# Inverse roots of the four stage norms: a GpSimd power and one Newton step on VectorE, in place of a bit seed and three steps on VectorE

### What does this kernel compute?

```python
def rms_norm(x, g):
    xf = x.astype(jnp.float32)
    y = xf * lax.rsqrt(jnp.mean(xf * xf, axis=-1, keepdims=True) + EPS)
    return (y * g.astype(jnp.float32)).astype(x.dtype)
...
    for layer in range(DEPTH):
        xn = rms_norm(h, mix_norm_g[layer])
        ...
        h = h + merged @ w_out[layer]
        xn = rms_norm(h, ffn_norm_g[layer])
        ...
    return rms_norm(h, final_norm_g)
```

### What was edited?

GpSimd raises sum + D x EPS to the power -0.5 for each tile, once VectorE has made that sum. VectorE makes the factor of one Newton step meanwhile, waits for the power, and applies the step, which also brings in the scale of the mean. The two tiles of a norm are handled one after the other in all four norms. The roots of the layer norms and of the final norm stay as they were.

```diff
+        minus_half = sb("minus_half", [P, 1])
...
+        root_made, sum_ready = sem("root_made"), sem("sum_ready")
...
+            def refine_root(order, n, i):
+
+                z, t, v = rms[:, i:i + 1], root[:, i, 3:4], root[:, i, 0:1]
+                dve.wait_ge(sumsq, 2 * n + i + 1)
+                dve.tensor_scalar(root[:, i, 1:2], small[:, i:i + 1], D * EPS, None, ALU.add).then_inc(sum_ready, 1)
+                order.mark(dve.tensor_scalar(v, small[:, i:i + 1], -16.0, -16.0 * D * EPS, ALU.mult, ALU.add))
+                dve.wait_ge(root_made, 2 * n + i + 1)
+                dve.wait_ge(order.sem, order.value())
+                order.link(dve.tensor_scalar(t, z, z, v, ALU.mult, ALU.mult))
+                order.link(dve.tensor_scalar(z, t, 48.0, z, ALU.add, ALU.mult))
+
             def norm_scale(n, between=None):
 
-                sums = [small[:, i:i + 1] for i in range(NT)]
-                ready = lambda i: dve.wait_ge(sumsq, 2 * n + i + 1)
-                for i in rsqrt_steps(order, sums, 1.0 / D, ready, apart=between is not None):
+                for i in range(NT):
+                    refine_root(order, n, i)
                     if n < 3:
                         dve.tensor_scalar(xn_tok[:, i, :], h[:, i, :], rms[:, i:i + 1], None, ALU.mult)\
                            .then_inc(xn_ready, 1)
...
+            def norm_root(n):
+
+                for i in range(NT):
+                    pool.wait_ge(sum_ready, 2 * n + i + 1)
+                    pool.tensor_tensor(rms[:, i:i + 1], root[:, i, 1:2], minus_half[:, :], ALU.pow)\
+                        .then_inc(root_made, 1)
+
+            order.link(pool.memset(minus_half[:, :], -0.5))
+            norm_root(0)
             pool.wait_ge(rel_in, 16)
...
             load_params(1)
+            norm_root(1)
+            norm_root(2)
             conv_taps(1)
...
             pool.tensor_copy(token, token_i.rearrange("p (i s) -> p i s", i=NT)).then_inc(route_const, 1)
+            norm_root(3)
             for i in range(NT):
                 pool.wait_ge(xg_ready, i + 1)
```

### What does the profiler show before the change?

How to read it: one execution, slowest core, us unless ns; L and a number is a source line. 1 busy time by engine, 2 the same in 40 slices (tenths; PEclk the granted TensorE clock), 3 DMA queues, 4 the chain that set the end, 5 groups by cost and what they waited for, 6 DMA issues and landing times.

```text
span 1701.7 us, 28115 instructions
## 1 busy us (share of the span) xinstructions
PE 1653.2 (97%) x9304; PEld 1438.6 (85%) x9304; DVE 1418.8 (83%) x1714; ACT 1166.9 (69%) x1470; POOL 163.9 (10%) x140
## 2 busy tenths in 40 slices
PE   7899999999998999999999999999999999999996
PEld 7889999999897999788888888888888888888885
DVE  6998766555699876699999998999999998989996
ACT  4676544444466754478878878878878878788784
POOL 1534000000043411000000000000000000000001
PEclk9999999999999999999999999999999999999998
DMA  9865656666575457499999999999999999999992
GB/s 292 204 177 146 200 160 186 185 185 185 148 182 154 136 164 219 129 347 384 368 352 381 367 344 388 368 344 382 368 355 376 368 357 376 357 371 368 356 371 94
DMA packets 318057, 476.10 MB, mean 280 GB/s; under 512 B 14832, under 2 KB 162320, under 8 KB 317984
## 3 DMA queue, kind: packets, MB, share of 16 engines
q1 hardware_dynamic: 314752, 464.58, 79.9%
q0 software_dynamic: 3232, 10.58, 2.1%
HBM read 472.61 MB, written 2.49 MB: 279 GB/s over the span
## 4 chain that ended last, share of the span: by engine, by line
PE 87%; DVE 8%; issue 2%; ACT 2%; DMA 1%; SPq 1%; DVEq 0%; ACTq 0%
PE bank L1190 27%; PE bank L1192 27%; PE bank L1191 27%; DVE wlo L684 2%; DVE cacc L793 2%; PE bank L1451 1%; ACT whi L400 1%; DMA raw<-in_w_in_dram 1%; PE bank L1427 1%; PE bank L1299 1%; PE bank L1319 0%; SPq L273 0%; DVE h L1021 0%; DVE root L715 0%; PE bank L1287 0%
## 5 line engine op out<-in xcount | busy, mean ns | idle before, releaser
L684 DVE TENSOR_TENSOR wlo<-raw,whi 128x1024 fp32r<-128x1024 f32 x882 | 1060.0, 1229 | 207.0 <-ACT whi L400 192.6
L400 ACT ACTIVATE whi<-raw 128x1024 fp32r<-128x1024 f32 x882 | 927.4, 1059 | 318.9 <-PE bank L1192 302.8
L1190 PE MATMUL bank<-whi,br_ab 128*128 128x512 f32 x968 | 383.2, 396 | 1.3 <-DVE br_ab L988 1.1
L1192 PE MATMUL bank<-whi,br_ab 128*128 128x512 f32 x968 | 378.1, 391 | 0.0
L1191 PE MATMUL bank<-wlo,br_ab 128*128 128x512 f32 x968 | 377.4, 390 | 0.0
L1190 PE MATMUL bank<-x_hi,whi 128*128 128x256 f32 x1056 | 302.9, 287 | 8.4 <-ACT stat L448 5.0
L1191 PE MATMUL bank<-x_lo,whi 128*128 128x256 f32 x1056 | 299.6, 284 | 0.0
L1192 PE MATMUL bank<-x_hi,wlo 128*128 128x256 f32 x1056 | 299.5, 284 | 0.0
L1192 PEld LDWEIGHTS bank<-whi,br_ab 128*128 128x128 f32 x968 | 182.1, 188 | 38.6
L1190 PEld LDWEIGHTS bank<-whi,br_ab 128*128 128x128 f32 x968 | 182.3, 188 | 37.4 <-issue 1.2
L1190 PEld LDWEIGHTS bank<-x_hi,whi 128*128 128x128 f32 x1056 | 203.2, 192 | 12.1 <-issue 9.3
(11 more groups left out here) (222 smaller groups left out, 1417.6 us busy)
## 6 DMA issues: line engine op xcount, KB each, us to landing
raw<-in_moe_w_gate_dram SPq DMA_DIRECT2D x224, 512.0 KB, 5.5
raw<-in_moe_w_up_dram SPq DMA_DIRECT2D x224, 512.0 KB, 6.0
raw<-in_moe_w_down_dram SPq DMA_DIRECT2D x224, 512.0 KB, 5.2
raw<-in_w_in_dram SPq DMA_DIRECT2D x104, 512.0 KB, 4.1
raw<-in_ffn_w_gate_dram SPq DMA_DIRECT2D x22, 512.0 KB, 3.9
raw<-in_ffn_w_up_dram SPq DMA_DIRECT2D x22, 512.0 KB, 3.8
raw<-in_ffn_w_down_dram SPq DMA_DIRECT2D x22, 512.0 KB, 3.6
raw<-in_w_out_dram SPq DMA_DIRECT2D x16, 512.0 KB, 4.2
```

What stands on the lines that cost most here:

```text
L400: act.activation(whi[:, u % SPLIT, :], raw[:, u % RAW, :], ACT.Copy).then_inc(hi_made, 1)
L684: dve.tensor_tensor(wlo[:, u % SPLIT, :], raw[:, u % RAW, :], whi[:, u % SPLIT, :], ALU.subtract).then_inc(lo_made, 1)
L1190: pe.matmul(out_ap, a[0], b[0], start=first, stop=False)
L1192: return pe.matmul(out_ap, a[1], b[0], start=False, stop=last)
```

### What were the times without the change?

| what | value |
|---|---|
| time, median of 3 runs | 1704.5 us (1704.44 to 1704.52) |
| profiled execution | 1703.41 us, its span 1701.7 us |
| TensorE matmul busy | 1653.2 us (97%) |
| VectorE busy | 1418.8 us (83%) |
| ScalarE busy | 1166.9 us (69%) |
| GpSimd busy | 163.9 us (10%) |
| chain that ended last, by engine | TensorE 87%, VectorE 8%, ScalarE 2%, issue 2%, DMA 1% |
| mean granted TensorE clock | 0.992 of full speed |

### What was predicted before the run?

VectorE's chain from the sum of squares to the scaled tile was taken to bound the kernel where the change acts, TensorE waiting. Norm 0 absorbed, norm 2 +1.05 and norms 1 and 3 +0.4 gave +1.5 us: 1706.0 us, range 1702.0 to 1713.5.

### Faster or slower?

The kernel needs nearly the same time, 0.21% less.

| | before | after |
|---|---|---|
| median | 1704.43 us (12 runs, 1703.39 to 1705.83) | 1700.89 us (12 runs, 1699.73 to 1701.65) |
| profiled execution, its span | 1703.41 us, 1701.7 us | 1700.5 us, 1698.8 us |
| VectorE busy | 1418.8 us | 1411.1 us |
| GpSimd busy | 163.9 us | 167.8 us |

The ratio is 0.9979, with a 95% interval of 0.9971 to 0.9986: 2.4 to 4.9 us faster. The forecast was 1706.0 us, slower by 1.5 us, with a range from 1702.0 us.

A forecast was written before the change was run, and what follows sets the result against it.

The forecast's parts named there:

- the price of the power, X = 1.26 us: GpSimd's time X for one 128x1 power, taken as likeliest 1.26 us from an addition of the same shape.
- break-even at 1.15 us: For one tile alone, the new chain of 0.9 + X equals the old 2.06 us at X = 1.15.
- 6X - 6.1 us: Cost of the whole change over norms 1, 2 and 3, as a function of the power's time X.
- faster by 0.2%: Faster side, chance 0.1: said to need X near 0.3 at every tile.
- the second tile at 0.19 us: Case of a second tile's power as short as the 128x4 cast: about 1 us faster instead.
- The fear of a slow power: Software power at X = 2.5 us: norms 1 and 3 lose 1.35 per chain, norm 2 3.5; +9 us, 1713.5 us.
- The formula of the chain: A tile's new chain at the norms: sum, two hand-overs, power and one Newton step, 0.9 + X us.
- The hand-overs of 0.1 us each: In each tile's chain, one hand-over to GpSimd and one back, 0.1 us each, an estimate.
- Six equal chains: Both tiles' chains of norms 1, 2 and 3 count on the path; norms 1 and 3 together +0.4 us.
- Norm 2 without its interleaving: Norm 2's tiles, no longer interleaved, take 5.0 us against 3.96: +1.05 us.
- Norm 0 off the path: Norm 0's delay is absorbed, as the chain of waits stands on the weight load from 9.82 for 13.42 us.
- Elsewhere nothing moves: Outside the norms no time changes: GpSimd is idle at the norms and its later-issued loads have slack.

### Why was the prediction wrong?

**The main cause of the result.** The change makes the root chains on the path shorter. A 128x1 power on GpSimd takes 0.55 to 0.58 us, so a tile's chain, from VectorE's first small operation to the scaling, takes 1.38 us where the bit seed and three steps took 2.06 us. Between the two traces the norms ahead of the dense feed-forward, the second mixing stage and the experts (norms 1, 2 and 3) lose 0.67, 0.55 and 0.99 us, 2.2 us of the 2.9 us between the profiled executions (the medians are 3.5 us apart, 2.4 to 4.9). With each power computed twice, which lengthens every chain by 0.6 us, the kernel took 1705.59 us and all of the gain was gone: in its trace these norms are 0.57 us longer in sum than in the kernel before, and its time was 0.8 us over that of the kernel before beside it (-0.9 to +2.2). With the power twice in norm 3 alone the kernel took 1702.26 us against 1700.89. The chains aren't all of it: a fall of TensorE's clock behind norm 3, told below, is in the trace before and not in the trace after, and makes 1.6 us there.

**The step that failed: the price of the power, X = 1.26 us.** The prediction had no row of a power and took an addition of the same shape, a single one in the loop over the experts, as the likeliest price. It had the 0.19 us cast beside it, and put break-even at 1.15 us, and then took the likeliest case on the wrong side of it. The power measured 0.56 us, 0.7 us less, times six chains. An addition of 128x512 on GpSimd takes 1.29 us in the same trace, so an addition of one column at 1.26 us can't be paid by its elements; that was a sign that the row carried something besides its arithmetic, and what it carries wasn't tested. The Trainium skill, "GPSIMD Engine Reference", section "Instruction dispatch", puts one step of an instruction's way, the dispatch inside GpSimd's cores, at one indirect call, tens of cycles. The power's 0.55 us in this trace has room for such a step, but no run here splits it.

**Figures that don't follow from its own sum.** The prediction gave the cost as about 6X - 6.1 us. By that, the whole change breaks even at X = 1.02 and not at the 1.15 of a lone tile; faster by 0.2% (3.4 us) needs X = 0.45 at every tile, not 0.3; and the second tile at 0.19 us makes it 1.7 us faster, not 1. The range began at 1702.0 us, which is X = 0.60 at every tile. So the cast's price at every tile (1699.5 us) lay outside it, and the measured 0.56 us too.

**The fear of a slow power** (2.5 us, +9 us) didn't come true: the raising to a power was cheaper than that addition.

**The formula of the chain held.** The prediction put a tile's chain at 0.9 us (VectorE's sum, two hand-overs and one Newton step) plus X. It measured 1.38 us with X = 0.56 (0.82 + X) and 2.01 with the power twice, X = 1.17 (0.84 + X). The hand-overs of 0.1 us each had no row behind them and were over-sized: GpSimd starts 0.23 us after the start of VectorE's 0.15 us sum, so 0.08 us after it, and VectorE goes on 0.04 us after the power. The sum 6X - 6.1 gives -2.7 us at 0.56, 1701.7 us: with the right X it gives the right sign, and a time 0.8 us over the measured median. That it comes so near is in part luck, as it has no term for the clock and counts 0.5 us more than the chains gained.

**Six equal chains were nearly right.** The prediction counted both tiles of norms 1, 2 and 3. In norms 1 and 3 the saving of tile 0 (2.05 us to 1.41 and 1.40, 0.65 us each) doesn't count in full, because VectorE then waits for the last matmul of the stage before. The timeline of VectorE in norm 1 after the change shows it:

```profile
250.56 0.75 DVE L754 TENSOR_SCALAR xn<-h,rms 128x1024 f32<-128x1024 f32 x1
252.09 1.29 DVE L780 TENSOR_TENSOR h<-bank,h 128x512 f32<-128x512 f32 x2 [0.78 <-PE bank L1204]
```

Norm 1 gains by tile 1 alone, 0.67 us; norm 3, where this wait is only 0.24 us, gains 0.99. The prediction counted these chains in full where they grow over the old 2.06 us. No run has a chain that long (2.01 us with the power twice), so this isn't shown.

**Norm 2 without its interleaving** was forecast at +1.05 us and gained 0.55 us. The interleaving is lost as foreseen, but two chains of 1.38 us and 0.66 us of scaling make 3.42 us, under 3.96. With the power twice, two chains of 2.01 us and the scaling make 4.68 us, and norm 2 was 0.70 us longer than in the kernel before: the form of that term was right.

**Norm 0 off the path held** as far as the traces tell. Tile 1 is scaled at 9.32 us instead of 9.91, but the stage then waits for weights. With the old norm 0 VectorE's part of the split that ends this wait starts at 24.36, 23.35, 24.63 or 23.36 us in four traces, with the new one at 23.34, 23.20 or 23.37 in three, and at 25.83 us with the powers computed twice. Two of the old one's four stand where the new ones do; a small effect of norm 0 by later or earlier loads isn't ruled out.

**"Elsewhere nothing moves" failed.** TensorE's clock moves between executions and kernels. In the kernel before it fell to 1.2 GHz for 3.4 us between 710 and 715 us in both traces, and this cost 1.6 us in the first expert (15.56 us against 13.99). It fell as well with the power in norms 0 to 2 alone and with all powers twice. It didn't fall with the change, with the power in norm 3 alone, with norm 3's power twice, or with eight more dummy matmuls in the kernel before. In the mixing stage it went the other way: the same kind of event at 515 to 523 us landed on work instead of an idle stretch and cost the changed kernel 0.83 us. The Trainium skill, "Advanced Engine Details and Errata", section "Clock Domains", notes that the PE array clock is gated to 1.2 GHz when idle. The traces agree in the mixing stage, where TensorE was idle from 514 us on and the clock fell, and not behind norm 3: there it was idle for 1.09 us ahead of the first expert both before, where the clock fell, and after the change, where it stayed, and with the power in norms 0 to 2 alone the clock fell at 702.5 us though TensorE was busy for at least 0.73 of every us from 699 on.

**What stays open** is what decides whether and where such a fall comes, and in what share of executions; each kernel but the one before has a single trace. The 2.2 us of the chains lie just under the interval of the gain (2.4 to 4.9 us), and three things on record bear on the rest.

- The parts don't add up well. The power in norm 3 alone gained 3.5 us (1701.29 us against 1704.83) and in norms 0 to 2 alone 2.5 us (1702.38), 6.0 in sum, while all four together gained 3.5. The norms themselves do add up in the traces (0.99 and 1.22 us). Each of these gains is known to 1.5 us or so either way, so this alone could be noise.
- What norm 2 gains may not last. In the three traces with the new norm 2 and single powers the mixing stage behind it took 230.5 to 230.7 us, in the four with the old one 229.9 to 230.3. Norm 2 and the stage together took 236.4 to 236.7 us with either norm, so no gain is left. With one trace to each kernel this can be chance.
- Of 54 executions of the kernel before beside these runs, 25 took over 1705 us, all with a mean granted clock of 0.990, and neither of its two traces (1703.41 and 1704.54 us) is one of these. The changed kernel's twelve all took under 1701.7 us, eleven of them at 0.991 or 0.992.

So the 2.2 us of the chains are shown, and how much of the other 1.3 us of the median is this clock is not. With the chains alone the median would have been about 1702.2 us, an estimate from 1704.43 - 2.21.

### What carries over to other kernels?

A chain of dependent one-column operations is paid by their number: ten small VectorE operations and their waits took 2.06 us, and four with a trip to an idle GpSimd and back took 1.38, though the trip left VectorE idle for 0.6 us. Before such a trade, look for the break-even price of the unknown operation; if it lies between two rows that might stand for it, the forecast should have both cases inside its range, and not a point on one of them. And where VectorE then waits for the last matmul anyway, as at tile 0 of norm 1, a shorter chain gives nothing.

### What did the runs show of the hardware that was not expected?

- A GpSimd power over 128x1 takes 548 to 582 ns in the changed kernel, also as the first one after 193 us of idling, while a 128x1 addition there takes 1257 to 1266 ns in the loop over the experts (seven in the trace before). A second power behind the first starts 0.63 to 0.66 us after it.
- A fall of TensorE's clock costs by what TensorE had to do in it. The mixing stage with the one at 515 to 523 us is 0.83 us longer in the changed kernel, where matmuls run in it from about 517.5 us, than before, where they start at about 519.
- TensorE's clock also fell with TensorE at work. With the power in norms 0 to 2 alone the granted clock was 0.63 in 702 to 704 us, and TensorE had been busy for 2.00 and 1.72 us of the two 2 us stretches ahead, in part with matmuls of 8 columns.
- Two executions of the same kernel differ by such events and by the first loads: the first addition of norm 1 came at 246.79 and at 247.78 us in the two traces of the kernel before, while its norms 1, 2 and 3 agree within 0.01 us. A difference of 1 us is read from matching stretches and not from whole spans.
